# Value products of attention issued one step later on TensorE

### What is the reference?

```python
# differential (chunk-causal), 4 heads, two maps each
p1 = softmax(where(mask, q1 @ k1.T * scale, -inf))
p2 = softmax(where(mask, q2 @ k2.T * scale, -inf))
o  = (p1 - lam * p2) @ v
# sliding window of 2 chunks of 64, 4 query heads on 2 key heads, with a sink
e = exp(sc - m);  p = e / (e.sum(-1) + exp(sink - m));  o = p @ v
# forgetting attention (causal), 4 heads
cum = cumsum(log_sigmoid(f_logit + f_bias))
o = softmax(where(causal, q @ k.T * scale + cum_q - cum_k, -inf)) @ v
# then, with the convolution group yb
mix = concatenate([ya, yb, yc, yd]) @ w_out
```

### What does the change do?

The plan gets one more turn of its loop. In each turn the order is as it was: transposes of step s-2, scores of step s, values; but the values are now those of step s-3. ScalarE's and VectorE's items keep their order, save that the output read, which hangs on the values item, comes one turn later in the plan.

```diff
-    for s in range(len(steps) + 2):
+    for s in range(len(steps) + 3):
         if s in at:
             plan.append(at[s])
-        if s >= 2:
+        if 2 <= s < len(steps) + 2:
             plan.append(("turn", s - 2))
         if s < len(steps):
             plan.append(("scores", s))
-        if s >= 2:
-            plan.append(("values", s - 2))
+        if s >= 3:
+            plan.append(("values", s - 3))
     return steps, plan
```

### Where does the old version spend its time?

The page is one execution under the profiler, slowest core; times in us unless marked ns, Lnnn a source line. Parts: engine busy times, 40 slices in busy tenths (PEclk is TensorE's granted clock), DMA queues, the critical chain, the costliest instruction groups (busy, mean ns, idle before and its releaser), DMA issues.

```text
span 2051.9 us, 27752 instructions
## 1 busy us (share of the span) xinstructions
PE 1903.6 (93%) x8296; PEld 1259.2 (61%) x8297; DVE 1109.4 (54%) x1905; ACT 820.2 (40%) x1396; POOL 457.3 (22%) x395
## 2 busy tenths in 40 slices
PE   6999989997998999998998989999999999999991
PEld 3464647564564447886574446777776777777771
DVE  4794525234353215104331747777777777777764
ACT  3014323233354011215302125656665666666654
POOL 4600000101001221000003302333333343334330
PEclk9999999999999999999999999999999999999996
DMA  5310000000024003303202258989999999999975
GB/s 187 103 41 21 1 21 21 1 1 1 1 103 164 31 31 103 103 1 109 82 1 99 104 222 297 342 305 333 312 352 319 353 313 352 315 320 330 322 216 199
DMA packets 100731, 334.91 MB, mean 163 GB/s; under 512 B 20519, under 2 KB 50331, under 8 KB 75712
## 3 DMA queue, kind: packets, MB, share of 16 engines
q1 hardware_dynamic: 76592, 278.20, 36.1%
q0 software_dynamic: 21888, 51.58, 10.4%
q10 hardware_dynamic: 2192, 4.32, 0.5%
HBM read 301.38 MB, written 60.82 MB: 177 GB/s over the span
## 4 chain that ended last, share of the span: by engine, by line
PE 62%; DMA 23%; DVE 5%; ACT 5%; issue 4%; POOLq 0%; SPq 0%; POOL 0%; DVEq 0%; ACTq 0%
DMA acc<-arena,idx_out 22%; PE psum L832 14%; PE psum L1174 7%; PE psum L986 5%; PE psum L1194 4%; PE psum L1033 4%; PE psum L888 4%; PE psum L861 3%; PE psum L1084 3%; PE psum L920 3%; PE psum L805 3%; PE psum L1022 3%; PE psum L1063 2%; PE psum L1077 1%; PE psum L1161 1%
## 5 line engine op out<-in xcount | busy, mean ns | idle before, releaser
L1961 DVE TENSOR_TENSOR gu_lo<-gu_w,gu_hi 128x1024 fp32r<-128x1024 f32 x296 | 343.0, 1220 | 147.2 <-ACT gu_hi L1507 147.2
L1507 ACT CAST gu_hi<-gu_w 128x1024 fp32r<-128x1024 f32 x296 | 288.9, 1059 | 7.5 <-issue 7.5
L832 PE MATMUL psum<-arena 128*128 128x512 f32 (+1 forms) x640 | 281.7, 600 | 8.3 <-issue 3.2
L1194 PE MATMUL psum<-arena 128*128 128x512 f32 x592 | 273.7, 605 | 1.2 <-ACT arena L1534 1.2
L1174 PE MATMUL psum<-gu_hi,xgT_hi 128*128 128x512 f32 x592 | 237.7, 401 | 1.1 <-DVE xgT_lo L1951 1.1
L1174 PE MATMUL psum<-gu_hi,xgT_lo 128*128 128x512 f32 x592 | 231.7, 391 | 0.0
L1174 PE MATMUL psum<-gu_lo,xgT_hi 128*128 128x512 f32 x592 | 231.2, 391 | 0.0
L777 POOL DMA_INDIRECT acc<-arena,idx_out x74 | 131.1, 1772 | 395.3 <-DMA acc<-arena,idx_out 345.5
L832 PEld LDWEIGHTS psum<-arena 128*128 128x128 f32 (+1 forms) x640 | 119.9, 189 | 160.8 <-issue 158.3
L1541 ACT COPY arena<-psum 128x1024 f32<-128x1024 f32 x74 | 75.1, 1015 | 267.6 <-PE psum L1194 172.3
L1657 DVE TENSOR_REDUCE negm<-psum 128x1 f32<-128x256 f32 (+7 forms) x128 | 84.1, 672 | 176.6 <-PE psum L892 176.5
(11 more groups left out here) (270 smaller groups left out, 2832.3 us busy)
## 6 DMA issues: line engine op xcount, KB each, us to landing
gu_w<-in_exp_wg SPq DMA_DIRECT2D x65, 1024.0 KB, 8.2
gu_w<-in_exp_wu SPq DMA_DIRECT2D x65, 1024.0 KB, 8.7
arena<-in_exp_wd SPq DMA_DIRECT2D x65, 1024.0 KB, 9.5
h_res<-arena SPq DMA_DIRECT2D x16, 512.0 KB, 2.6
arena<-h_res SPq DMA_DIRECT2D x16, 512.0 KB, 7.4
arena<-in_xkv SPq DMA_DIRECT2D x8, 1024.0 KB, 7.6
arena<-in_w_in SPq DMA_DIRECT2D x12, 512.0 KB, 6.8
arena<-in_x SPq DMA_DIRECT2D x8, 512.0 KB, 7.2
```

Of the source, the lines that this page charges most:

```text
L832: mm = nc.tensor.matmul(dst[0:m, HALF * half:HALF * half + HALF], w[:, k, c0:c0 + m], hT[:, k, HALF * half:HALF * half + HALF], start=(k = ...
L1194: mm = nc.tensor.matmul(wide[1][:, HALF * c:HALF * c + HALF], hT_exp[:, b, k, :], wd_w[b][:, k, HALF * c:HALF * c + HALF], start=(k == 0), ...
L1507: nc.scalar.copy(gu_hi[b][:, q // 2, U * (q % 2):U * (q % 2) + U], gu_w[b][:, q // 2, U * (q % 2):U * (q % 2) + U]).then_inc(gu_rounded, 1)
L1961: nc.vector.tensor_tensor(gu_lo[b][:, q // 2, cols_q], gu_w[b][:, q // 2, cols_q], gu_hi[b][:, q // 2, cols_q].bitcast(F32), ALU.subtract) ...
```

### What were the times without the change?

| | before |
|---|---|
| time, median of 3 | 2053.92 us (2050.52 to 2056.32) |
| the profiled execution's own time | 2053.66 us |
| its span | 2051.9 us |
| TensorE (PE) busy | 1903.6 us, 93% |
| VectorE (DVE) busy | 1109.4 us, 54% |
| ScalarE (ACT) busy | 820.2 us, 40% |
| TensorE busy in 170 to 400 us | 216.61 of 230 us |
| TensorE busy in 400 to 545 us | 123.56 of 145 us |
| TensorE busy in 545 to 640 us | 88.22 of 95 us |

### What was expected?

TensorE was taken to hold the chain of waits in many-key steps, VectorE and ScalarE in short ones. Projections 3 us, logarithm 1 us and attention's end 1.5 us sum to 5.5 us: 2053.9 to 2048.4 us, range 2041.5 to 2054.5 us.

### What happened to the run time?

Change in run time: -0.59%.

| | before | after |
|---|---|---|
| time, median of 5 | 2056.20 us (2050.52 to 2059.43) | 2044.76 us (2039.61 to 2046.31) |
| ratio | | 0.9941, 95% interval 0.9923 to 0.9959 |
| span of the profiled execution | 2051.9 us | 2042.9 us |
| first maximum to the end of attention | 458.8 us (170.93 to 629.75) | 448.9 us (170.21 to 619.16) |
| TensorE busy in 400 to 545 us | 123.56 us | 129.24 us |

The kernel became 0.59% faster, and the medians lie 11.4 us apart. The ratio and its interval are taken over all single times, so they can differ a little from the quotient of the two medians. The end of attention is here the first transpose of L958, which follows the last value products at once. In the profiled executions it became 9.9 us shorter; 0.7 us more came from an earlier start, and 1.6 us went back after attention, which makes the 9.0 us between the spans.

What follows compares the result with a forecast made beforehand.

Steps and rivals of the forecast that it cites:

- within 0.3%: Whole kernel: the time stays within 0.3% of before, chance 0.53; faster by over 0.3% had 0.42.
- the stated range: Whole kernel: predicted time of 2048.4 us, with a range of 2041.5 to 2054.5 us.
- What is won is part of the copy waits: TensorE's idle time before value products, 22.3 us in 29 waits, is what there is to win; not all on the path.
- The sliding-window steps give nothing: Sliding-window steps: VectorE and ScalarE alone set 2.15 us a step; about 5 us of TensorE's waits only move to the transposes.
- The logarithm of the forget gate, about 1 us: At the forget gate's logarithm, where 2.39 us were waited, perhaps 1 us comes free.
- The end of attention, about 1.5 us: Last two steps, copies not covered by scores: of 3.3 us waited about 1.5 us should go.
- The projections, 0.3 us each and 3 us in all: After about ten projections: only ScalarE's copy is saved, some 0.3 us each, 3 us, as the next scores want the bank emptied.
- The feared loss at the changes from long to short steps: Seven changes from eight-key to one- or two-key steps: 1 us later each, 2061 us; slower by over 0.3% had chance 0.05.

### Why was the prediction right in its direction and short in size?

The main cause of the faster kernel: TensorE's queue no longer stands at the value products while ScalarE is busy with the bank of a projection, a table load or a copy. It has an older step's products to do, whose copy is long finished. In the profile attention became 9.9 us shorter (458.8 to 448.9 us), and TensorE's idle time in it 10.9 us less. The lower clock counts against the changed kernel here: the cumulative sum and the long projections of queries and keys, in which TensorE never idles, took 3.35 us more than at the full clock, before the change 1.87 us more. With this taken off on both sides attention became 11.4 us shorter. With the values alone late, and the output read of VectorE left where it was, attention took 449.7 us and the kernel 0.63% less time (interval 0.48 to 0.78%). With the values late only in the 49 steps among the later projections and in the forgetting attention it took 450.4 us, which is 9.6 of the 11.4 us; with them late only in the other 47 steps 458.9 us, which is 2.2 us less than before when the clock's part is taken off in the same way.

The forecast was a gain of 5.5 us, 0.27%, and "within 0.3%" was given the larger chance. The measured 0.59% (interval 0.41 to 0.77%) lies inside the stated range, but it is twice the forecast, and the less likely of the two outcomes came.

- **What is won is part of the copy waits.** It was said that 22.3 us of waits bound the gain and that only a part lies on the path. That held: 9.9 us came out of attention.
- **The sliding-window steps give nothing.** It was said that TensorE has slack there, as a step's sum follows that of the step before on VectorE and ScalarE alone, and that about 5 us of waits would only move to the transposes. The steady steps bear the outcome out: a step still takes 2.14 us. The reason was half read: in most of these steps the chain of before ran through the copy, the value products and the transposes, at the same 2.15 us. The two rings were tied, so taking one away won nothing. The copy waits there were also more than said, 8.7 us in 13 waits (465 to 505 us), and not all of them moved: from the cumulative sum's end to the next projection the kernel took 37.92 us instead of 39.53 us. Of these 1.6 us, which were put at nothing, some 0.7 us are the place of a stretch with the lower clock and about 1 us is won at the two ends of the section. In the differential steps the maxima of step 4 to step 15 lie 49.95 us apart in both kernels.
- **The logarithm of the forget gate, about 1 us.** From the last projection before it to the cumulative sum the lead grew by 1.1 us, from 4.91 to 5.99 us. But 0.5 us of that belongs to the wait after that projection, which is of the same kind as those of the three before it, so the logarithm itself gave about 0.6 us.
- **The end of attention, about 1.5 us.** From the transposes of the last step but one to the end took 7.06 us before and 6.98 us after, though one more step's products (14 matmuls, 1.7 us from their start to the next transposes) lie in it now: 1.7 us.
- **The projections, 0.3 us each and 3 us in all: this step failed in its size.** It was argued that the next scores want the same bank emptied, so that only the copy itself would be saved. The bank's wait is real: 0.71 and 0.79 us of it are seen after two projections. But ahead of those scores TensorE now does an older step's values and the next step's transposes, 0.8 to 1.5 us of work that used to stand behind the wait. It was also argued from one long wait of 1.84 us, and the trace of before had three more after projections: 1.86, 1.92 and 1.47 us. The four became 0.71, 0, 0.79 and 0 us, and after each of the short value projections the period fell from 10.54 to 10.05 us, by 0.49 us for a wait of 0.35 us. All projections together gave about 6.5 us where 3 us were forecast. This is a remainder and was not measured by itself: what is left of the 11.4 us once the 0.6 us of the logarithm, the 1.7 us of the end, about 1 us of the change of heads and the 1.6 us of the sliding-window section are taken off. That another order on ScalarE does not do it was shown by putting its copy ahead of the bank's emptying: the values' waits fell by 6.3 us, the scores' waits for the banks rose by about 5 us, and attention took 461.3 us.
- **The feared loss at the changes from long to short steps did not come.** It was priced at 1 us at each of seven changes; the plan has only three changes from an eight-key to a one-key step, so the 2061 us were too high from the start. The long values now stand between short steps' scores and transposes. But there TensorE had been waiting as well: three copy waits, 0.7 us together, at the change of heads at 578 us are gone, and one of 0.2 us for VectorE stands in their place. It is work that fills a gap. From the last eight-key step of the first pair of heads to that of the second, the lead grew by 0.9 us, which the forecast did not count.
- **The rest of the measured time.** The medians differ by 11.4 us and attention by 9.9 us. What lies beyond is no larger than the scatter after attention: a kernel that moved nothing but VectorE's read, and whose attention was as long as before, came out 0.36% faster in one measurement and 0.19% in another. For the same reason the measured times alone cannot split the gain among the steps; the split above rests on one profile of each kernel.

A short wait can cost more than its length: 0.49 us came back for 0.35 us. The Trainium skill, "TensorE: Matmul & The Clock Gate", section "Step-by-step: what each phase is for", states that one matmul's drain overlaps the fill of the next, and that an isolated one cannot hide it. By that rule a wait also shows the drain before it, and the trace agrees in the sign, with 0.14 us beyond the wait.

### What carries over to other kernels?

On an engine that runs its queue in order, put between a producer and its consumer the work whose inputs are oldest, and look for it where the other engine has an extra duty (a bank to empty, a table to load), not in the steady steps. An idle sum by itself says little: of 22.3 us of waits before one instruction 9.9 us were worth something, and which ones was to be read from who holds the chain in each stretch. A piece of a chain of a few steps can mislead: two rings of waits can have the same period (2.15 us here), and then taking one of them away won nothing. A wait for a helper that owes two things was not cured by swapping them at every place (457.8 against 457.0 us of attention); it was filled with other work. And before two stretches of single profiles are compared, the clock in their busy stages has to be taken off: it hid 2.4 us in one of these experiments.

### What did the runs show of the hardware that was not expected?

The clock of TensorE falls to its lower level in different places in executions of the same code. After attention, in code that no experiment touched, the windows around 1000 us and 1188 us show a granted clock of 0.89 and 0.72 in the profile of before, and 1.00 in both profiles of the kernel with the read moved; each episode cost its stage 1.7 us. In the changed kernel one such episode fell on the cumulative sum: the clock was 0.83 in 451 to 461 us, and the sum took 9.65 us instead of 8.05 us. In both kernels TensorE had waited in the steps around the logarithm before the clock fell (granted clock 0.79 in 449 to 457 us before). With only VectorE's read moved the same sum took 8.01 us in one profile and 9.55 us in another, so the order of TensorE's work alone does not decide it. The Trainium skill, "TensorE: Matmul & The Clock Gate", section "What's actually happening", says of the slow matmuls at a kernel's start that the same kernel meets different numbers of them from run to run; these profiles agree in kind, in the middle of a kernel and with 1.7 us for an episode.

Value products of two steps can overlap in TensorE. At the end of attention the changed kernel runs those of the last two steps, 16 and 16, one behind the other. They write to different halves of the output's partitions. At the border between them five intervals between starts are 52 to 57 ns, where nearly all others are 109 ns, and the 32 take 3.26 us from their start to the next transposes, where two separate runs of 16 took 1.86 us each before. The kernels with the values alone late and with the late values in the 49 later steps show the same five short intervals. Why they overlap no run here tells.
